# Three products of constants on TensorE ahead of each of the picks 59 to 62 of an expert layer

## The diff under test

Ahead of each of the picks 59, 60, 61 and 62 (`PICKS` is 64) TensorE multiplies the identity by the first 512 columns of the constants, three times, into bank 5, which nothing reads after that. The products wait for nothing and signal nothing. In program order they stand behind the sums of the pick before and ahead of the gates' products.

```diff
         GATES_BEFORE = range(PICKS - 5, PICKS - 1)
+        BUSY_BEFORE, BUSY_BANK = range(PICKS - 5, PICKS - 1), 5
...
+                def keep_busy(n):
+
+                    for _ in range(n):
+                        nc.tensor.matmul(banks[:, BUSY_BANK, :], ident, con[:, 0:512], start=True, stop=True)
+
                 for j in range(PICKS):
                     since = j - GROUP_PICKS
+                    if j in BUSY_BEFORE:
+                        keep_busy(3)
                     if j in COPY_AT:
```

## The program it belongs to

```
h += PEER(RMSNorm(h))         # each of 8 heads of a token picks 16 of 16384 experts:
                              #   u = expert_in[idx]; act = gelu(x . u) * softmax weight
                              #   sum over the picks of act * expert_out[idx]
h += sigmoid(RMSNorm(h) @ w_gate) * (p @ w_proj)
```

## Baseline

| | |
|---|---|
| time, median of 3 runs | 405.38 us |
| profiled execution, span of its slowest core (core 3) | 403.7 us |
| spans of the 8 cores | 398.2 to 403.7 us |
| busy: TensorE, VectorE, ScalarE, GpSimd | 263.8, 219.6, 104.3, 126.5 us |
| chain that ended last: DMA, TensorE, VectorE, ScalarE | 39%, 36%, 16%, 2% |

### Its profile

One profiled execution on the slowest core, in us unless ns is written; L12 is line 12 of the kernel. 1 busy time (PEld: TensorE's weight loads), 2 busy tenths in 40 slices (PEclk: granted clock), 3 DMA queues, 4 the chain that ended last, 5 costly groups with the idle time before them and its releaser, 6 DMA issues.

```text
span 403.7 us, 4981 instructions; the slowest of 8 cores (398.2 to 403.7 us)
## 1 busy us (share of the span) xinstructions
PE 263.8 (65%) x1872; PEld 143.7 (36%) x1872; DVE 219.6 (54%) x549; ACT 104.3 (26%) x229; POOL 126.5 (31%) x103
## 2 busy tenths in 40 slices
PE   0999890999989999996765718731533333333755
PEld 0888460656556778753431102100000100000222
DVE  1653961676663554125449998549745444454452
ACT  2661413232365641021024211111101400000014
POOL 3003422186636600002250725631532523331000
PEclk9999997799999999999985555555555555555599
DMA  6989699997111049999999999999999999999980
GB/s 142 340 258 325 193 135 201 200 331 269 58 52 54 0 157 360 300 331 334 313 325 334 343 338 330 340 340 338 329 336 333 334 338 338 333 343 334 337 294 28
DMA packets 21015, 108.16 MB, mean 268 GB/s; under 512 B 2752, under 2 KB 3264, under 8 KB 12288
## 3 DMA queue, kind: packets, MB, share of 16 engines
q0 software_dynamic: 9360, 67.11, 49.2%
q1 hardware_dynamic: 11632, 40.74, 34.3%
HBM read 107.56 MB, written 1.46 MB: 270 GB/s over the span
## 4 chain that ended last, share of the span: by engine, by line
DMA 39%; PE 36%; DVE 16%; issue 5%; ACT 2%; SPq 1%; POOL 0%; DVEq 0%; ACTq 0%; POOLq 0%
DMA turned_ring<-in_experts,idx 21%; DMA query_ring<-in_experts,idx 12%; DMA w_raw<-in_w_blocks 6%; PE banks L778 6%; PE banks L543 6%; PE banks L603 2%; PE banks L604 2%; PE banks L609 2%; PE banks L605 2%; PE banks L936 2%; PE banks L611 2%; PE banks L610 2%; PE banks L679 2%; DVE turned_ring L1593 1%; DVE first_ring L1593 1%
## 5 line engine op out<-in xcount | busy, mean ns | idle before, releaser
L523 POOL DMA_INDIRECT first_ring<-in_experts,idx x30 | 35.1, 1169 | 97.0 <-DVE idx L1541 46.6
L936 PE MATMUL banks<-first_ring,spread 128*32 128x256 f32 x240 | 31.6, 618 | 43.8 <-DVE spread L1603 43.7
L1593 DVE CUSTOM_DVE_ANT_0 first_ring<-x_dup,first_ring 128x1024 f32<-128x1024 f32 x30 | 36.6, 1222 | 26.6 <-DMA first_ring<-in_experts,idx 26.6
L486 POOL TENSOR_TENSOR w_lo<-w_raw,w_hi 128x1024 fp32r<-128x1024 f32 x12 | 28.9, 2418 | 64.6 <-ACT w_hi L955 64.6
L1106 ACT ACTIVATE act_z<-z 128x1 f32<-128x1 f32 x64 | 12.9, 203 | 127.9 <-DVE z L1593 125.5
L936 PE MATMUL banks<-turned_ring,spread 128*32 128x256 f32 x192 | 24.2, 593 | 28.4 <-DVE spread L1603 28.4
L1593 DVE CUSTOM_DVE_ANT_0 turned_ring<-x_dup,turned_ring 128x1024 f32<-128x1024 f32 x24 | 29.4, 1225 | 22.8 <-DMA turned_ring<-in_experts,idx 22.8
L523 POOL DMA_INDIRECT turned_ring<-in_experts,idx x23 | 24.2, 1050 | 32.5 <-PE banks L936 20.8
L936 PEld LDWEIGHTS banks<-first_ring,spread 128*32 128x32 f32 x240 | 6.0, 138 | 67.7 <-DVE spread L1603 67.1
L936 PE MATMUL banks<-query_ring,spread 128*32 128x256 f32 x80 | 10.8, 634 | 26.4 <-DVE spread L1603 26.4
L603 PE MATMUL banks<-nT_hi,w_hi 128*128 128x512 f32 x64 | 28.0, 438 | 0.0
(11 more groups left out here) (232 smaller groups left out, 539.9 us busy)
## 6 DMA issues: line engine op xcount, KB each, us to landing
w_raw<-in_w_blocks SPq DMA_DIRECT2D x15, 512.0 KB, 8.6
wq_sb<-in_w_q SPq DMA_DIRECT2D x4, 1024.0 KB, 14.6
w_o<-in_w_out SPq DMA_DIRECT2D x4, 1024.0 KB, 13.4
w_query<-in_w_query SPq DMA_DIRECT2D x2, 2048.0 KB, 11.2
w_query_late<-in_w_query SPq DMA_DIRECT2D x2, 2048.0 KB, 14.4
w_g_early<-in_w_gate SPq DMA_DIRECT2D x1, 2560.0 KB
x_sb<-in_x SPq DMA_DIRECT2D x4, 512.0 KB, 10.3
rel_bias<-rel_skew SPq DMA_DIRECT2D x2, 1024.0 KB
```

The lines of the kernel that those rows point to most:

```text
L486: nc.gpsimd.tensor_tensor(w_lo[:, s, :], w_raw[:, b % RAW_RING, :], w_hi[:, s, :].bitcast(F32), ALU.subtract).then_inc(lo_made, 1)
L523: nc.gpsimd.indirect_dma_start(out=gathered_rows(j, 0, 2 * D), out_offset=None, in_=experts, in_offset=bass.IndirectOffsetOnAxis(ap=idx[:, ...
L936: t = nc.tensor.matmul(banks[quarter(r), Y_BANKS[j // GROUP_PICKS], 0:QUARTER_D], spread[:, j % 2, :], gathered_rows(j, D + r * QUARTER_D, ...
L1593: nc.vector.tensor_tensor_reduce(out=rows_in, in0=x_dup[j // GROUP_PICKS][:], in1=rows_in, scale=1.0, scalar=0.0, op0=ALU.mult, op1=ALU.ad ...
```

## Forecast, written ahead of the run

TensorE was to become the limit: turns of 0.45 (sums) + 2.6 + 0.3 + 0.85 (gates) = 4.2 us put pick 63 5.8 us late, 4.4 without width changes; 5 us was taken, giving 410.4 us, between 408.6 and 412.6.

## Timing with the edit

The kernel now needs 1.2% more time.

The kernel with the products took 410.82 us (median of 4 runs, 409.42 to 412.3); the kernel before took 405.54 us beside it (405.32 to 406.49). The ratio is 1.012 with a 95% interval of 1.0089 to 1.0152: 3.6 to 6.2 us slower. In the profiled executions the slowest core's span went from 403.7 to 408.7 us; the slowest is now core 4.

What follows compares the result with a forecast made beforehand.

Steps and rivals of the forecast that it cites:

- The price of a product: TensorE, ahead of picks 59 to 62: 512 columns cost about 0.86 us, so three products make 2.6 us.
- The change of width: TensorE, each turn with products: about 0.3 us added for changing array width there and back.
- The turn and the sum: TensorE from pick 58: one turn 4.2 us, pick 63 5.8 us late, 4.4 without width changes; 5 us taken.
- a spread waits for its own pick's rows: Near the kernel's end: TensorE waits for each pick's spread, which waits for that pick's gathered rows; no size given.
- the clock in these stretches is already full; nothing is left to win there: TensorE in the last picks' stretches: clock already full, so holding it busy gains nothing.
- a core whose clock has not yet risen: At pick 58, such a core would pay up to 2.6 us more for its first three products.
- The strongest way to the other side: Three products take 1.3 us, vanish in 1.7 us idleness, cores keep their clock: 405.0 us; faster by over 0.2%: chance 0.03.

## Review

### Why the prediction was right

The main cause of the slowdown is TensorE's program order at the end of the kernel: twelve products that nothing reads stand ahead of the sums of the last picks and make each of four turns (from one pick's sums to the next pick's) 4.2 us long, longer than the time between the picks' data: before, those turns were 3.24, 3.25, 2.67 and 1.32 us on the slowest core. The chain of waits of the kernel after has TensorE alone from the sums of pick 58 to the lift, with 4 x 2.77 = 11.1 us of products on it; that stretch is 17.96 us against 12.09 us on the slowest core before. The kernel took 410.82 us, 5.28 us more than before by the medians; 410.4 was forecast, in a range of 408.6 to 412.6.

1. **The price of a product.** The prediction took 0.86 us for a plain float32 product of 512 columns, from sums of 256 columns that occupied TensorE for 0.45 us. It is 0.86 us: with one product instead of three in each turn the time from products to gates fell from 2.77 to 1.05 us.

2. **The change of width.** About 0.3 us a turn was added for going from quarters of the array to its full width and back. The traces show 0.12 us going in (0.57 us from the sums to the products, 0.45 to the gates before the change) and 0.19 us coming out, 0.31 together.

3. **The turn and the sum.** 4.2 us were forecast for a turn, 4.20 to 4.23 measured. From pick 58 on the forecast gave 5.8 us with the changes of width and 4.4 without (by its own terms 4.6, which is 5.8 less four times 0.3), and 5 was taken between them without a reason. The changes of width do cost 0.31 us a turn, so 5.8 was the sum that held on the core it was read from: 17.96 us against its 12.09, 5.87 more. The time rose by 5.28 us, 3.6 to 6.2 by the interval. The slowest core is another in each execution, and over the cores the stretch from pick 58 to the lift grew by different amounts: it is 17.96 us on all eight with the products, and 11.93 to 12.87 on seven cores without, which is 5.1 to 6.0 us more. That the chosen 5 lies so near to 5.28 is in part luck.

4. **Where the cost falls.** The sum counted four turns at one length, and kernels with half of the products show that they aren't worth the same alone. Products ahead of picks 59 and 60 alone cost nothing (ratio 1.0003, interval 0.9966 to 1.0041): pick 60 came 8.4 us behind pick 58 instead of 6.5, and the lag was made up while TensorE would have waited for picks 61 to 63. Products ahead of picks 61 and 62 alone cost 0.81% (0.49 to 1.13%), 3.3 us. In the whole change the early lag of 1.9 us is no longer made up, since the two turns behind it have no idle time left, and it comes on top: 1.9 + 3.3 = 5.2 us, which fits the 5.28 us of the whole (the 3.3 us are known to 2.0 to 4.6). Why the last turns were the short ones shows in VectorE's order: it takes the dot product of pick j+1 ahead of the spread of pick j, so a spread waits for the rows of the next pick too. Only the spreads of picks 61 and 62 stand one behind the other (at 391.53 us before the change, two in 0.66 us). The prediction's step that a spread waits for its own pick's rows left this out; no term of its sum hangs on it.

5. **The columns, not the instructions.** With all twelve products cut to 8 columns the kernel took 0.32% more (0.03 to 0.61%), where the whole change took 1.2%. This was more than was forecast for that kernel, at most 0.1%. In its profiled execution three cores were at half the clock in the last turns; they took 15.0 to 18.4 us from pick 58 to the lift, the other five 12.2 to 13.5. And even at the full clock three narrow products take 0.76 us to the gates. Of that 0.19 is the change of width, and the rest, 0.57 us for six records, is 0.1 us each with 8 columns streamed. By the Trainium skill, "TensorE: Matmul & The Clock Gate", section "LDWEIGHTS (loading the stationary operand)", the load of a weight takes a time that goes with its columns, which gives an estimate of 107 ns for 128 columns. The 0.11 us from one record to the next agree at the full clock, but at half the clock it is 0.22 us, and the weight loads' own records last 0.19 us at the full clock; that the load sets the price is not shown.

6. **The clock.** The step "the clock in these stretches is already full; nothing is left to win there" was read from one core and was too narrow. On the slowest core it held. On core 0 of the kernel before the granted clock was 1.00 from 377 to 386 us and then fell, after TensorE had stood idle for 1.83 and 2.07 us ahead of two picks, to a mean of 0.54 from 386 to 390 us (length, PE busy, granted clock, DMA share, GB/s):

   ```profile
   386.00:390.00 4.00, 2.53 (x32) 0.54 0.24 93
   ```

   That core ended at 402.2 us and didn't set the time. The other seven kept 1.00 there, with single idle times of up to 2.29 us, so what made core 0 lose it isn't shown. In the kernel after all eight cores had 1.00 from 380 to 400 us. In the execution profiled the clock was full on every core, then, and the kernel was still 5.28 us slower. The fear that a core whose clock has not yet risen would pay up to 2.6 us more didn't come about there: every group of three products took 2.84 us on every core. With products ahead of picks 61 and 62 alone, the clock of two cores fell just after the first group had begun, and that group took 4.54 us.

The strongest way to the other side, products at twice the speed that vanish in the idle time, fell with the first point: 0.86 us each. What the held clock is worth by itself wasn't isolated by any run.

### What to carry to other kernels

Work without waits on an in-order engine is free only as long as its turn, changes of array width included, is shorter than the time between the data of two steps; read that time from the starts of the steps, step by step, since the time at the end may be much shorter than before it (3.2 us between early picks here, 1.3 us at pick 62). Where no idle time stands ahead of a step, as at pick 62, its start is the engine's own turn, and the data were there sooner. A lag in an early step costs nothing if idle time lies behind it, so the same products cost nothing measurable in front of picks 59 and 60 and 3.3 us in front of picks 61 and 62. Products made to hold TensorE's clock have to be priced by the columns they stream, and set against the clock of the core that ends last. Products of 8 columns were cheap at the full clock, but in the execution profiled three of eight cores took the last turn at half the clock.

### What the runs showed of the hardware that was not expected

- **A busy engine at half the clock.** With products of 8 columns core 7's TensorE shows 4.00 of 4.00 us busy from 380 to 396 us, and a granted clock of 0.50 throughout (1.2 GHz). Turns took 4.10 us there and 2.22 us on core 2 at 1.00. A full busy column counts records that overlap (the sums at 391.33 us last 1.08 us, and the products behind them start at 392.34), and doesn't tell that the clock is full. By the Trainium skill, "TensorE: Matmul & The Clock Gate", section "What's actually happening", the array has two clocks, 1.2 and 2.4 GHz, and the lower is the default that activity releases; the rows' 0.50 and 1.00 are these two levels. On core 7 the rows shown busy for 16 us did not release it.
- **Eight columns cost far more than a 64th of 512.** Six records of 8 columns start about 0.11 us apart at the full clock ((0.83 - 0.26) / 5, from the group's length and its records' 256 ns) and 0.22 us apart at half ((1.45 - 0.36) / 5), against 0.43 us for 512 columns at the full clock: a 64th of the columns takes a quarter of the time.
- **A change between full width and quarters** costs 0.31 us for both ways at the full clock, the same for one product as for three. The weight loads show a reason that fits, though no run isolates it: from sums to gates, without a change of width, the first load starts 0.21 us ahead of the first product (382.96 and 383.17 us before the change), and at a change it starts with it (382.27 us for both, with the products).
